# First expert's rows from one-hot products on chip instead of an indirect gather, with the index, gate and bias products moved between its weight slabs

**Profiler page.** The page is one execution under the profiler, slowest core; times in us unless marked ns, Lnnn a source line. Parts: engine busy times, 40 slices in busy tenths (PEclk is TensorE's granted clock), DMA queues, the critical chain, the costliest instruction groups (busy, mean ns, idle before and its releaser), DMA issues.

```text
span 1485.2 us, 17115 instructions
## 1 busy us (share of the span) xinstructions
PE 1448.5 (98%) x6730; PEld 1019.6 (69%) x6731; DVE 1219.3 (82%) x996; ACT 1042.8 (70%) x838; POOL 275.7 (19%) x97
## 2 busy tenths in 40 slices
PE   7999999989999999999999999999999999999995
PEld 6777776556667666667666666666667666667663
DVE  5868856368999988888888888888888888888884
ACT  5555542226887787787778888788787877787873
POOL 0000000006522211212222122221222221222211
PEclk9999999988999999999999999999999999999998
DMA  5221024229999999999999999999999999999973
GB/s 212 86 86 57 29 103 154 102 98 373 400 390 383 383 378 373 380 387 378 385 384 376 379 371 386 383 376 384 379 388 385 379 377 375 384 382 381 384 293 79
DMA packets 93411, 459.01 MB, mean 309 GB/s; under 512 B 10000, under 2 KB 10128, under 8 KB 60528
## 3 DMA queue, kind: packets, MB, share of 16 engines
q1 hardware_dynamic: 82496, 427.19, 73.8%
q0 software_dynamic: 7728, 25.33, 7.7%
q10 hardware_dynamic: 3104, 5.36, 1.0%
HBM read 440.52 MB, written 19.43 MB: 310 GB/s over the span
## 4 chain that ended last, share of the span: by engine, by line
PE 96%; DVE 2%; issue 1%; DMA 0%; ACT 0%; SPq 0%; POOL 0%; POOLq 0%; DVEq 0%; ACTq 0%
PE ps L1616 16%; PE ps L1620 16%; PE ps L1623 16%; PE ps L1632 8%; PE ps L1637 8%; PE ps L1634 8%; PE ps L1365 7%; PE ps L1530 4%; PE ps L1380 3%; PE ps L1603 1%; PE ps L1609 1%; PE ps L1440 1%; PE ps L1457 1%; PE ps L1645 1%; PE ps L1483 1%; PE ps L1493 1%
## 5 line engine op out<-in xcount | busy, mean ns | idle before, releaser
L1096 DVE TENSOR_TENSOR w_lo<-ring,w_hi 128x2048 fp32r<-128x2048 f32 x384 | 870.0, 2287 | 123.5 <-PE ps L1623 84.3
L683 ACT ACTIVATE w_hi<-ring 128x2048 fp32r<-128x2048 f32 x384 | 734.5, 1922 | 187.0 <-PE ps L1623 158.8
L1616 PE MATMUL ps<-w_hi,ht_hi 128*96 128x512 f32 x1024 | 283.5, 398 | 3.0 <-issue 3.0
L1620 PE MATMUL ps<-w_hi,ht_lo 128*96 128x512 f32 x1024 | 279.4, 394 | 0.0
L1623 PE MATMUL ps<-w_lo,ht_hi 128*96 128x512 f32 x1024 | 278.4, 393 | 0.0
L462 POOL DMA_INDIRECT sums<-HT,list_row x28 | 156.8, 5600 | 458.8 <-ACT HT L751 418.7
L1620 PEld LDWEIGHTS ps<-w_hi,ht_lo 128*96 128x96 f32 x1024 | 166.2, 162 | 71.8
L1623 PEld LDWEIGHTS ps<-w_lo,ht_hi 128*96 128x96 f32 x1024 | 165.8, 162 | 71.6
L1616 PEld LDWEIGHTS ps<-w_hi,ht_hi 128*96 128x96 f32 x1024 | 160.9, 162 | 65.9 <-issue 3.7
L1632 PE MATMUL ps<-w_hi,act_hi 128*96 128x512 f32 x496 | 137.5, 399 | 0.0
L1637 PE MATMUL ps<-w_lo,act_hi 128*96 128x512 f32 x496 | 135.0, 394 | 0.0
(11 more groups left out here) (262 smaller groups left out, 1274.7 us busy)
## 6 DMA issues: line engine op xcount, KB each, us to landing
ring<-in_w SPq DMA_DIRECT2D x384, 1024.0 KB, 8.1
ring<-in_w_in SPq DMA_DIRECT2D x13, 1024.0 KB, 5.1
ring<-in_w_out SPq DMA_DIRECT2D x2, 2048.0 KB, 11.9
X<-in_x SPq DMA_DIRECT2D x4, 512.0 KB, 6.7
h_rows<-HT ACTq DMA_DIRECT2D x4, 512.0 KB, 2.7
sums<-X SPq DMA_DIRECT2D x4, 512.0 KB, 14.7
ring<-in_w_in SPq DMA_DIRECT2D x4, 256.0 KB, 5.9
n2row<-in_n2r ACTq DMA_DIRECT2D x1, 512.0 KB, 6.3
```

Of the source, the lines that this page charges most:

```text
L683: nc.scalar.activation(w_hi[g % HIGHS][:, :], slot_of(g), ACT.Copy).then_inc(whi_ready, 1)
L1096: TT(w_lo[g % LOWS][:, :], slot_of(g), w_hi[g % HIGHS][:, :].bitcast(f32), ALU.subtract).then_inc(wlo_ready, 1)
L1616: MM(ps[0:CAP, c, :], a_hi, hi[:, c * W:(c + 1) * W], start=k == 0, stop=False)
L1620: MM(ps[0:CAP, c, :], a_lo, hi[:, c * W:(c + 1) * W], start=False, stop=False)
```

**Starting point.**

| | value |
|---|---|
| median of 3 runs | 1487.87 us |
| the profiled execution, time and span | 1486.97 us, 1485.2 us |
| TensorE matmul busy | 1448.5 us, 98% |
| VectorE busy | 1219.3 us, 82% |
| ScalarE busy | 1042.8 us, 70% |
| GpSimd busy | 275.7 us, 19% |
| mean granted TensorE clock | 0.988 |
| share of TensorE in the chain that ended last | 96% |
| HBM traffic over the span | 310 GB/s |

**Task.**

```python
x = x + (mixed @ w_out[l]).astype(x.dtype)
h2 = rms_norm(x, norm2_w[l])
x = x + moe_ffn(h2, w_router[l], b_router[l], w1[l], b1[l], w2[l], b2[l])
...
def moe_ffn(h, w_router, b_router, w1, b1, w2, b2):
    logits = (ht @ w_router + b_router).astype(jnp.float32)
    top_val, top_idx = lax.top_k(logits, TOP_K)
    gates = jax.nn.softmax(top_val, axis=-1)
    ...
    def expert_block(args):
        xb, e = args
        u = xb @ w1[e] + b1[e]
        glu = jnp.minimum(u[:, :D_FF], SWIGLU_LIMIT)
        lin = jnp.clip(u[:, D_FF:], -SWIGLU_LIMIT, SWIGLU_LIMIT)
        act = glu * jax.nn.sigmoid(SWIGLU_ALPHA * glu) * (lin + 1.0)
        return act @ w2[e] + b2[e]
```

**Change tried.** The rows of expert 0 are no longer gathered. TensorE multiplies each 128-column piece of the normed rows h2, still on chip, with the one-hot matrix (8 pieces, 4 token blocks each, 32 products in float32), which gives the transposed rows directly, in two halves with separate semaphores. The last block of h2 is made in two steps: VectorE multiplies X by the norm weights before the row scale is known, and ScalarE applies the scale. The transposes of the gates, the index and gate products of experts 0 to 2 and the eight bias products move between the matmuls of slabs 0 to 5 of the first expert; the bias products use two banks in turn. The loads of slabs 6 and 8 no longer wait for the stores of h2 and for the gathers. The store of X to `sums` is issued ahead of the load of slab 17 instead of slab 12.

```diff
+        first_hot = cut(14976, NB * CAP, NB, CAP)
...
                         sp.wait_ge(op_done, 2 * NB)
-                        for b in range(NB):
-                            sp.wait_ge(h2_stored[b], 16)
-                    if g == 8:
-                        sp.wait_ge(row_in, 16)
-                        sp.wait_ge(second_in, 16)
-                    if g == RING:
+                    if g == RING + 5:
...
                 pool.wait_ge(h2_stored[b], 16)
-            pool.wait_ge(idx_ready, 1)
-            fetch(hrow, place_idx[0:CAP, 0:1], row_in)
+            pool.wait_ge(hrT_done, 1)
             pool.wait_ge(idx_ready, 2)
-            fetch(yrows, place_idx[0:CAP, 1:2], second_in)
+            fetch(hrow, place_idx[0:CAP, 1:2], row_in)
+            pool.wait_ge(entry_ready, 3)
+            for j in range(8):
+                enter(j)
             for p in range(NE + 2):
...
                 if n < NE:
-                    pool.wait_ge(hrT_done, n if p else 1)
+                    pool.wait_ge(hrT_done, n)
                     if n < EARLY:
...
                     fetch(hrow, place_idx[0:CAP, n:n + 1] if n < EARLY else list_idx[0:CAP, n:n + 1], row_in)
-                if p == 0:
-                    pool.wait_ge(entry_ready, 3)
-                    for j in range(8):
-                        enter(j)
...
                 nc.scalar.activation(msx[:, NB + b:NB + b + 1], msx[:, NB + b:NB + b + 1], ACT.Sqrt).then_inc(sd_x, 1)
+                if b == NB - 1:
+                    act.wait_ge(h2_scaled, 1)
+                    act.wait_ge(rs_x, 2 * NB)
+                    nc.scalar.activation(h2[:, b, :], h2[:, b, :], ACT.Copy, scale=rsx[:, NB + b:NB + b + 1]).then_inc(h2_ready, 1)
                 act.wait_ge(h2_ready, b + 1)
...
             w_high(2, 2)
-            for b in range(NB):
-                act.wait_ge(h2_stored[b], 16)
-            act.wait_ge(gT_done, 1)
-            nc.scalar.activation(gates_st[0:3 * NE, :], ps[0:3 * NE, 2, :], ACT.Copy).then_inc(gT_ready, 1)
-            act.wait_ge(b1_in, 32)
-            for half, raw in enumerate((b1_sb, b1_two[:, :])):
-                nc.scalar.activation(b1_st[:, half, :], raw, ACT.Copy).then_inc(b1hi_ready, 1)
-            act.wait_ge(eye_ready, 1)
-            nc.scalar.activation(sel[:, :], ident[:, 0:CAP], ACT.Identity, scale=0.0, bias=eye[:, 0, 0:1]).then_inc(sel_ready, 1)
-            rows_high(0, 0)
+            act.wait_ge(first_rows, 1)
+            nc.scalar.activation(ht_hi[:, 0, 0:4 * CAP], ps[:, 6, CAP:5 * CAP], ACT.Copy).then_inc(first_hi, 1)
+            w_high(3, 3)
+            act.wait_ge(hrT_done, 1)
+            nc.scalar.activation(ht_hi[:, 0, 4 * CAP:8 * CAP], ps[:, 7, CAP:5 * CAP], ACT.Copy).then_inc(hthi_ready, 1)
+
+            def bias_parts():
+
+                for b in range(NB):
+                    act.wait_ge(h2_stored[b], 16)
+                act.wait_ge(gT_done, 1)
+                nc.scalar.activation(gates_st[0:3 * NE, :], ps[0:3 * NE, 4, :], ACT.Copy).then_inc(gT_ready, 1)
+                act.wait_ge(b1_in, 32)
+                for half, raw in enumerate((b1_sb, b1_two[:, :])):
+                    nc.scalar.activation(b1_st[:, half, :], raw, ACT.Copy).then_inc(b1hi_ready, 1)
+                act.wait_ge(eye_ready, 1)
+                nc.scalar.activation(sel[:, :], ident[:, 0:CAP], ACT.Identity, scale=0.0, bias=eye[:, 0, 0:1]).then_inc(sel_ready, 1)
...
                                       table.rearrange("(c p e) v -> p c (e v)", c=MAX_CHUNK, p=CAP)).then_inc(list_in, 16)
-                    if g >= 3:
+                    if g == 4:
+                        bias_parts()
+                    if g >= 4:
                         w_high(g, s)
...
                     TT(cell, bank(w if w < 4 else w % 2), cell, ALU.add).then_inc(res_ready, 1)
-                if b == 3:
-                    choose(2)
-                norm_x(b, NB + b)
-                h2_out(b)
+                if b < NB - 1:
+                    norm_x(b, NB + b)
+                    h2_out(b)
+            k = 2 * NB - 1
+            v.wait_ge(res_ready, 2 * NB)
+            TT(h2[:, NB - 1, :], X[:, NB - 1, :], n2row[:, :], ALU.mult).then_inc(h2_scaled, 1)
+            v.wait_ge(sq_x, k + 1)
+            TS(msx[:, k:k + 1], ssx[:, k:k + 1], 1.0 / D, EPS, ALU.mult, ALU.add).then_inc(ms_x, 1)
+            choose(2)
+            v.wait_ge(sd_x, k + 1)
+            nc.vector.reciprocal(rsx[:, k:k + 1], msx[:, k:k + 1]).then_inc(rs_x, 1)
             choose(3)
...
-                TT(onehot, iota_s[:, 0:CAP].unsqueeze(1).to_broadcast([P, NB, CAP]), spread(posm[:, n, :], CAP), ALU.is_equal
+                TT(onehot if n else first_hot, iota_s[:, 0:CAP].unsqueeze(1).to_broadcast([P, NB, CAP]), spread(posm[:, n, :], CAP), ALU.is_equal
                    ).then_inc(hot_ready, 1)
...
-            v.wait_ge(h2_stored[2], 16)
             hot(0)
...
                          gate4[:, :, k:k + 1].to_broadcast([P, NB, NE]), ALU.mult)
-            places(0, 0)
             link(ins)
...
                 cell = X[:, w // 2, w % 2 * W:(w % 2 + 1) * W]
-                TT(cell, bank(BIAS_BANK[w]), cell, ALU.add).then_inc(bias_added, 1)
+                TT(cell, bank(4 + w % 2), cell, ALU.add).then_inc(bias_added, 1)
...
-            v.wait_ge(gate_done, 1)
-            place_gates(0).then_inc(gate_read, 1)
+            v.wait_ge(first_hi, 1)
+            TT(ht_lo[:, 0, 0:4 * CAP], ps[:, 6, CAP:5 * CAP], ht_hi[:, 0, 0:4 * CAP].bitcast(f32), ALU.subtract).then_inc(first_lo, 1)
+            entries()
+            v.wait_ge(hthi_ready, 1)
+            TT(ht_lo[:, 0, 4 * CAP:8 * CAP], ps[:, 7, CAP:5 * CAP], ht_hi[:, 0, 4 * CAP:8 * CAP].bitcast(f32), ALU.subtract
+               ).then_inc(htE_ready, 1)
+            v.wait_ge(h2_stored[2], 16)
             hot(1)
-            v.wait_ge(gT_ready, 1)
-            TT(gates_st[NE:2 * NE, :], ps[NE:2 * NE, 2, :], gates_st[NE:2 * NE, :].bitcast(f32), ALU.subtract
-               ).then_inc(gTlo_ready, 1)
-            places(1, 1)
-            place_gates(1).then_inc(gates_read, 1)
-            for w in (0, 1, 2, 3, 6, 7):
-                gate_bias(w)
-            rows_low(0, 0)
-            for w in (4, 5):
-                gate_bias(w)
-            entries()
             v.wait_ge(gT_done, 1)
...
             for p in range(NE + 1):
-                if p + 2 < EARLY:
-                    v.wait_ge(idx_done, p + 2)
-                    hot(p + 2)
+                if p == 1:
+                    v.wait_ge(idx_done, 3)
+                    hot(3)
                 for s in range(slabs_of(p)):
...
                         w_low(g)
-                    if p + 2 < EARLY and s == 2:
-                        places(p + 2, p + 2)
-                        place_gates(p + 2).then_inc(gates_read, 1)
-                    if p == 0 and s == 4:
+                    if p == 0 and s == 2:
+                        v.wait_ge(gT_ready, 1)
+                        TT(gates_st[NE:2 * NE, :], ps[NE:2 * NE, 4, :], gates_st[NE:2 * NE, :].bitcast(f32), ALU.subtract
+                           ).then_inc(gTlo_ready, 1)
+                    n = {(0, 2): 0, (0, 3): 1, (0, 5): 2, (1, 2): 3}.get((p, s))
+                    if n is not None:
+                        places(n, n)
+                        place_gates(n).then_inc(gates_read, 1)
+                    if p == 0 and s == 3:
+                        hot(2)
+                    if p == 0 and 3 <= s < 7:
+                        gate_bias(2 * s - 6)
+                        gate_bias(2 * s - 5)
+                    if p == 0 and s == 6:
                         v.wait_ge(b1hi_ready, 2)
...
                 pe.wait_ge(hot_ready, n + 1)
+                pe.wait_ge(gates_read, n)
                 for b in range(NB):
-                    m = MM(ps[0:CAP, 6, 0:3], onehot[:, b, :], tokens[:, n, b, :], start=b == 0, stop=b == NB - 1)
+                    m = MM(ps[0:CAP, 6, 0:3], (onehot if n else first_hot)[:, b, :], tokens[:, n, b, :], start=b == 0, stop=b == NB - 1)
                 m.then_inc(idx_done, 1)
-            def turn_rows(n, first=False, second=False):
-                pe.wait_ge(second_in if second else row_in, (1 if first or second else n) * 16)
-                rows = yrows if second else hrow
+            def turn_rows(n):
+                pe.wait_ge(row_in, n * 16)
                 for k in range(KD):
-                    m = TR(bank(6 + k // 4, (k % 4 + 1) * CAP, CAP), rows[:, k * P:(k + 1) * P], ident[0:CAP, 0:CAP])
+                    m = TR(bank(6 + k // 4, (k % 4 + 1) * CAP, CAP), hrow[:, k * P:(k + 1) * P], ident[0:CAP, 0:CAP])
                 m.then_inc(hrT_done, 1)
...
                 if first:
-                    pe.wait_ge(htE_ready, 1)
+                    pe.wait_ge(first_lo, 1)
                 for c in range(4):
...
-                MM(bank(BIAS_BANK[w]), gates_st[0:3 * NE, w // 2 * P:(w // 2 + 1) * P],
```

(76 more changed lines are left out.)

**Predicted.** TensorE, 98% busy, was taken to bound everything behind routing. Of 7.3 us gained, 3.5 plus about 1 go back in the slabs; the store wait puts the ninth slab near 365.5 against 364.76: +1 us, 1489.0, range 1483 to 1496.

**Outcome.** About level: a run takes 0.14% more time than it did.

The changed kernel takes 1488.79 us (median of 19 runs, 1487.85 to 1491.18) against 1486.78 us for the kernel before in the same session: ratio 1.0014, 95% interval 1.0008 to 1.0020. That is 2.0 us slower, small but outside the noise.

What follows compares the result with a forecast made beforehand.

Steps and rivals of the forecast that it cites:

- The head: Before slab 0: one-hot matrix ready near 322.0 instead of 323.3, 64 product passes ending near 331.5 if the clock lifts midway.
- The slower clock of the first slab: Slabs 0 and 1 no longer run slow, four matmuls taking about 1.0 us instead of 1.99: worth 2.3 us.
- Work between the slabs: Inside the first eight slabs: index products, bias products and gate transposes give back 3.5 us, waits for VectorE about 1 us.
- The store: Ahead of the ninth slab: X's store, issued near 355, takes 6 us plus about 2 to land; ninth slab near 365.5.
- The strongest way to the slower side: Before slab 0: products stay at half clock to 335.7, slabs, additions and store shift equally, 1495 us; slower overall given 0.35.

**Why the prediction held, and where its steps were off.**

The prediction was 1489.0 us, up 1.1 us on the 1487.87 it started from, because nearly all of a gain in the head would be lost to one wait. Measured: 1488.79 us against 1486.78, up 2.0 us. That the total was met within 0.2 us is luck: the starting time was 1.1 us too high and the change 0.9 us too small.

**The main cause.** The first expert starts 5.1 us earlier, but the store of the residual X to DRAM now leaves late, because the eight additions of the bias products to X were moved between the expert's slabs. The last ends at 354.3 us of the profile; 2.5 MB are then stored in one go and have landed 9.2 us later. ScalarE's read-out of the first expert's sums overwrites X, so it waits for that store until 363.5 us, and TensorE waits 5.89 us ahead of the ninth slab where it waited 2.03 us before. Of the 5.1 us gained, 2.0 are given back in the first eight slabs, 3.9 in that wait and 1.0 in the ninth slab at a lower clock: 1.7 us more than before at the start of the tenth slab. Storing each block of X as soon as its own additions were done, with no weight load ahead of them in the queue, brought the wait back to 2.03 us and the kernel to 1483.25 us; with 1 MB more than in the changed kernel ahead of the store the wait was 9.87 us and the time 1491.93 us.

**The head.** Said: the one-hot matrix is ready at 322.0, the 64 passes of the products end near 331.5 with the clock rising midway. Measured: 321.65, and 331.43; the products took 9.68 us at a granted clock of 0.50 up to about 326.6 us and 1.00 after. This was the least certain step, and it held, though that the clock would rise midway was assumed: none of the rows it was worked out from showed such products do that.

**The slower clock of the first slab.** Said: 2.3 us saved. Measured: slab 0 took 2.78 us at 2.4 GHz against 5.03 us before, 2.25 us saved.

**Work between the slabs.** Said: 3.5 us of products and transposes plus 1 us of waits for VectorE, 4.5 in all. Measured: the first eight slabs went from 26.19 to 28.17 us, with those 2.25 us saved, so 4.2 us were added. One wait is seen, for the remainders and gates ahead of the second index product: TensorE was idle for 0.34 us before it.

**The store.** Said: issued at 355, 8 us to land (2.5 MB at 418 GB/s and 2 us), read-out done and ninth slab at 365.5. Measured: issued at 354.3, 9.2 us, ninth slab at 365.50. The start was 0.7 us too late and the length 1.2 us too short, so that the ninth slab came out exact because two misses mostly cancelled. The length was the mis-sized term, and in it the rate: with the DMA engines fully busy the core moved 393 GB/s from 358 to 360 us and 264 from 360 to 362, not the 418 of the loads. What slowed it at the end is open; it was not the queue ahead, as with that queue empty the same store took 9.2 us too. The 2 us of landing had no row behind them; lone blocks of 0.5 MB later landed in 3.0 us, which less 1.3 us at 418 GB/s leaves 1.7, an estimate.

**The clock behind the wait.** This term was missing, and it is the main part of the missing microsecond. The longer wait was followed by 1.2 GHz through the whole ninth slab; with its index product that took 6.11 us, against 5.15 us before, where the clock rose sooner. With TensorE kept busy by spare products through the wait the same piece took 3.59 us, and the kernel 1487.88 us, a gain of 0.9 us that is close to the noise. In the profiles the gain is 1.5 us: of the 2.5 us, 0.2 went to a longer wait and 0.8 were lost again later, 0.5 of them around a wait for VectorE.

The strongest way to the slower side, products at half clock to their end and 1495 us, did not come: the clock rose at about 326.6 us.

**What to carry to other kernels.**

Work moved off the head into a stage that has room on TensorE still has its consumers: list what waits for the last piece of it (here a store, and behind the store a read-out that overwrites what is stored) before counting the head's gain. A store that frees a buffer should leave piece by piece, with no load that has 20 us to spare queued ahead of its last piece; either measure alone brought nothing here (1489.43 and 1488.94 us against 1488.79), both together 5.5 us. A wait of TensorE has two prices, its length and the clock behind it.

**What the runs showed of the hardware.**

- A store of 2.5 MB in five pieces, four of 0.5 MB from 128 partitions and one of 384 KB from 96, took 9.2 us with an empty queue, from the first issue to the read-out that waits for it: about 270 GB/s with the latency counted in (2,432 KB over 9.2 us). Its four 0.5 MB pieces were issued over 2.86 us; lone pieces took SyncE 0.32 us each. Why it accepts them more slowly together was not tested.
- After equal waits of 2.03 us the clock differed. In the kernel before it fell just after the ninth slab began (1.89 us for its first four matmuls); with the stores by block and the loads behind them it stayed at 2.4 GHz (1.14 us). The Trainium skill, in "TensorE: Matmul & The Clock Gate", section "Part 1: The HAM clock gate (the "warmup" mystery)", says that the activity window runs free of the work; the two profiles agree with that, as waits of the same length had different outcomes, but they do not show it: the work ahead of the wait differs a little too, and no run moved the wait alone. Part of the 5.5 us of that run is this clock: the wait is 3.86 us shorter and the ninth slab with its index product 2.53 us shorter. That makes 6.4 us, of which 0.6 are lost again soon after, around a wait of 0.43 us for VectorE's remainder of the activations, and 0.6 more by the end.
- Float32 products with 96 moving columns, begun at 321.75 us, were followed by a rise of the clock from 1.2 to 2.4 GHz near 326.6: 11 passes in the 2 us from 324, 20 in the 2 us from 328.
